# Expert weights of a mixture-of-experts step in 2 MB transfers into pairs of ring slots

## The edit

An expert's 12 transfers of 1 MB become 6 of 2 MB. Each fills two neighbouring slots with 16 KB contiguous per partition, from 16 KB contiguous in HBM: two gate chunks (0 and 2, or 4 and 6), two up chunks (1 and 3, or 5 and 7), or two down chunks. TensorE's order of work stays; it waits for the pair that holds a chunk, and a pair is refilled when both its chunks have been used. Twelve slots serve the experts in six pairs; slot 12 is no longer refilled. Partition p now holds rows 4p to 4p+3 of w_down instead of rows p, 128+p, 256+p and 384+p, and the columns of the hidden activations are transposed in the same order. The waits ahead of the first transfers and of the w_pg tiles follow the pairs.

```diff
--- before.py
+++ after.py
@@ -35,7 +35,6 @@
 CH_IN = 32
 CH_PLE = 2
 CH_EXP = 12
-NCH = E * CH_EXP
 PG_SLOTS = 4
 MIX_ORDER = list(range(TC, KD - 1)) + list(range(TC)) + [KD - 1]
 GATE_ORDER = [k for u in range(KD // 2) for k in (u, u + KD // 2)]
@@ -64,23 +63,25 @@
 
 
 ROW_SLOTS = [4, 5, 6, 7, 12]
-PLE_SLOTS = [8, 0]
-FIRST_SLOTS = [9, 1, 10, 2, 11, 3, 8, 0]
-
-
-def chunk_slots():
-
-    out = list(FIRST_SLOTS) + list(FIRST_SLOTS) + list(ROW_SLOTS)
-    while len(out) < NCH:
-        out.append(out[len(out) - NS])
+PLE_SLOTS = [8, 9]
+N_PAIR = E * CH_EXP // 2
+PAIR_EXP = CH_EXP // 2
+FIRST_PAIRS = [0, 2, 10, 8]
+
+
+def pair_slots():
+
+    out = FIRST_PAIRS + FIRST_PAIRS + ROW_SLOTS[0:4:2]
+    while len(out) < N_PAIR:
+        out.append(out[len(out) - 6])
     return out
 
 
-CHUNK_SLOT = chunk_slots()
-PG_LO = CHUNK_SLOT[NCH - 13:NCH - 9]
-PG_HI = CHUNK_SLOT[NCH - 9:NCH - 5]
-Y_SLOTS = sorted(CHUNK_SLOT[NCH - 5:NCH - 2])
-FING_SLOT = CHUNK_SLOT[NCH - 2]
+PAIR_SLOT = pair_slots()
+PG_LO = [PAIR_SLOT[N_PAIR - 6], PAIR_SLOT[N_PAIR - 6] + 1, PAIR_SLOT[N_PAIR - 5], PAIR_SLOT[N_PAIR - 5] + 1]
+PG_HI = [PAIR_SLOT[N_PAIR - 4], PAIR_SLOT[N_PAIR - 4] + 1, PAIR_SLOT[N_PAIR - 3], PAIR_SLOT[N_PAIR - 3] + 1]
+Y_SLOTS = sorted([PAIR_SLOT[N_PAIR - 2], PAIR_SLOT[N_PAIR - 2] + 1, PAIR_SLOT[N_PAIR - 1]])
+FING_SLOT = PAIR_SLOT[N_PAIR - 1] + 1
 
 
 def landed_counts():
@@ -89,7 +90,7 @@
     loads = [(("in", n), n % NS_IN, 2 if n < CH_IN // 2 else 1) for n in range(CH_IN)]
     loads += [(("tile", t), 8 + t % PG_SLOTS, 1) for t in range(KD)]
     loads += [(("ple", k), PLE_SLOTS[k], 1) for k in range(CH_PLE)]
-    loads += [(("exp", g), CHUNK_SLOT[g], 1) for g in range(NCH)]
+    loads += [(("exp", g), PAIR_SLOT[g], 1) for g in range(N_PAIR)]
     loads += [(("tile", KD + t), PG_LO[t % PG_SLOTS], 1) for t in range(KD)]
     for key, s, n in loads:
         value[s] += 16 * n
@@ -421,18 +422,28 @@
         s, value = LANDED[kind, n]
         return slot_loaded[s], value
 
-    def used_chunk(g):
-
-        e, j = divmod(g, CH_EXP)
-        return PARTS * e + (j // 2 if j < 8 else j - 4) + 1
+    def pair_of(j):
+
+        if j < 8:
+            return j // 4 * 2 + j % 2, j // 2 % 2
+        return 4 + (j - 8) // 2, j % 2
+
+    def used_pair(g):
+
+        e, d = divmod(g, PAIR_EXP)
+        return PARTS * e + (2, 2, 4, 4, 6, 8)[d]
 
     gate_v = a["w_gate"].rearrange("l e (p k) f -> p (l e) (k f)", k=KD)
     up_v = a["w_up"].rearrange("l e (p k) f -> p (l e) (k f)", k=KD)
-
-    def expert_view(e, j):
-        if j < 8:
-            return (gate_v, up_v)[j % 2][:, bass.ds(e, 1), j // 2 * D:(j // 2 + 1) * D]
-        return a["w_down"].rearrange("l e (t p) d -> t p (l e) d", p=P)[j - 8, :, bass.ds(e, 1), :]
+    down_v = a["w_down"].rearrange("l e (p t) d -> p (l e) (t d)", t=4)
+
+    def pair_view(e, d):
+        half = d // 2 if d < 4 else d - 4
+        v = down_v if d >= 4 else (gate_v, up_v)[d % 2]
+        return v[:, bass.ds(e, 1), half * 2 * D:(half + 1) * 2 * D]
+
+    def pair_dst(s):
+        return ring[:, s:s + 2, :].rearrange("p s c -> p (s c)").unsqueeze(1)
 
 
     @block.sync
@@ -474,24 +485,26 @@
                 sp.wait_ge(acc_full, CT_OUT + t - PG_SLOTS + 1)
             load_tile(t)
         for k in range(CH_PLE):
-            sp.wait_ge(acc_full, CT_OUT + 12 + 1)
+            sp.wait_ge(acc_full, CT_OUT + 12 + k + 1)
             sp.dma_start(ring[:, PLE_SLOTS[k], :], a["w_ple"].rearrange("l (k p) c -> p (l k) c", p=P)[:, k, :])\
                 .then_inc(slot_loaded[PLE_SLOTS[k]], 16)
 
-        for g in range(NCH):
-            s = CHUNK_SLOT[g]
-            if g < 6:
-                sp.wait_ge(acc_full, CT_OUT + 13 + g // 2 + 1)
+        for g in range(N_PAIR):
+            s = PAIR_SLOT[g]
+            if g == 0:
+                sp.wait_ge(acc_full, CT_OUT + 14)
+            elif g < 3:
+                sp.wait_ge(acc_full, CT_OUT + 16)
+            elif g == 3:
+                sp.wait_ge(acc_full, CT_PG)
             elif g < 8:
-                sp.wait_ge(acc_full, CT_PG)
-            elif g < 16:
-                sp.wait_ge(main["used"], used_chunk(g - 8))
-            elif g < 16 + len(ROW_SLOTS):
+                sp.wait_ge(main["used"], used_pair(g - 4))
+            elif g < 10:
                 sp.wait_ge(gath_full, 2 * KD)
             else:
-                sp.wait_ge(main["used"], used_chunk(g - NS))
-            e, j = divmod(g, CH_EXP)
-            sp.dma_start(ring[:, s:s + 1, :], expert_view(e, j)).then_inc(slot_loaded[s], 16)
+                sp.wait_ge(main["used"], used_pair(g - 6))
+            e, d = divmod(g, PAIR_EXP)
+            sp.dma_start(pair_dst(s), pair_view(e, d)).then_inc(slot_loaded[s], 16)
 
         sp.wait_ge(table_out, 16)
         n_over = sp.value_load(offs[0:1, 40:41], min_val=0, max_val=MAX_OVER)
@@ -500,12 +513,12 @@
             with sp.Fori(0, n_over) as i:
                 e = sp.value_load(ov_dram[bass.ds(i, 1), 0:1], min_val=0, max_val=E - 1)
                 sp.wait_ge(over_free, i + 1)
-                for j in range(CH_EXP):
-                    sp.dma_start(ring[:, j:j + 1, :], expert_view(e, j)).then_inc(over_loaded, 16)
+                for d in range(PAIR_EXP):
+                    sp.dma_start(pair_dst(2 * d), pair_view(e, d)).then_inc(over_loaded, 16)
         sp.wait_ge(extra_done, 1)
         for t in range(KD):
             if t < PG_SLOTS:
-                sp.wait_ge(main["used"], used_chunk(NCH - 13 + t))
+                sp.wait_ge(main["used"], used_pair(N_PAIR - 6))
             else:
                 sp.wait_ge(acc_full, CT_PG + t - PG_SLOTS + 1)
             load_tile(KD + t)
@@ -955,7 +968,7 @@
                 turn_slots()
             pe.wait_ge(sems["gated"], e + 1)
             for t in range(4):
-                mm = pe.matmul(ps[:, 1, t * WIN:(t + 1) * WIN], sgl[WIN:2 * WIN, t * P:(t + 1) * P],
+                mm = pe.matmul(ps[:, 1, t * WIN:(t + 1) * WIN], sgl[WIN:2 * WIN, :].rearrange("w (p t) -> w t p", t=4)[:, t, :],
                                ident[WIN:2 * WIN, WIN:2 * WIN], start=True, stop=True)
             mm.then_inc(sems["turned"], 1)
             if sems is main and e == 0:
@@ -993,8 +1006,12 @@
 
             if e:
                 pe.wait_ge(main["windows"], e)
-            expert(e, main, window, lambda j: ring[:, CHUNK_SLOT[CH_EXP * e + j], :],
-                   lambda j: pe.wait_ge(*landed("exp", CH_EXP * e + j)), between, gap)
+            def weights(j):
+                d, half = pair_of(j)
+                return ring[:, PAIR_SLOT[PAIR_EXP * e + d] + half, :]
+
+            expert(e, main, window, weights, lambda j: pe.wait_ge(*landed("exp", PAIR_EXP * e + pair_of(j)[0])),
+                   between, gap)
 
         for e in range(E):
             main_expert(e)
@@ -1007,11 +1024,12 @@
 
                 def over_wait(j):
                     if j == 0:
-                        pe.wait_ge(over_loaded, 16 * CH_EXP * (i + 1))
+                        pe.wait_ge(over_loaded, 16 * PAIR_EXP * (i + 1))
 
                 pe.wait_ge(over_free, i + 1)
                 pe.wait_ge(extra["windows"], i + 1)
-                expert(i, extra, lambda k: xwin[:, 0, k, :], lambda j: ring[:, j, :], over_wait, lambda j: None, lambda part: None)
+                expert(i, extra, lambda k: xwin[:, 0, k, :],
+                       lambda j: ring[:, 2 * pair_of(j)[0] + pair_of(j)[1], :], over_wait, lambda j: None, lambda part: None)
                 pe.wait_ge(extra["evac"], 2 * i + 2)
                 pe.wait_ge(extra["sel_ready"], i + 1)
                 for u in range(UNITS):
```

## The computation

```python
# D_MODEL 2048, N_EXPERTS 32, D_EXPERT 512, TOP_K 2
for grp in range(N_GROUPS):
    sl = slice(grp * EXPERTS_PER_GROUP, (grp + 1) * EXPERTS_PER_GROUP)
    hid = silu(einsum('nd,edf->nef', xt, w_gate[sl])) * einsum('nd,edf->nef', xt, w_up[sl])
    out = out + einsum('nef,efd->nd', hid * combine[:, sl, None], w_down[sl])
```

## Baseline

| | |
|---|---|
| median of 3 runs | 1544.65 us (1544.58 to 1548.73) |
| profiled execution, its time | 1546.77 us |
| its span | 1544.8 us |
| PE busy | 1426.0 us (92%) |
| DVE / ACT / POOL busy | 633.8 / 238.8 / 128.2 us |
| mean granted TensorE clock | 0.986 |
| moved | 482.67 MB, mean 312 GB/s |
| chain that ended last | PE 46%, DMA 43% |
| gate, up and down transfers | 128 each of 1024 KB, 26.0 to 26.4 us from issue to landing |

### Profiler output for the unedited kernel

The page is one execution under the profiler, slowest core; times in us unless marked ns, Lnnn a source line. Parts: engine busy times, 40 slices in busy tenths (PEclk is TensorE's granted clock), DMA queues, the critical chain, the costliest instruction groups (busy, mean ns, idle before and its releaser), DMA issues.

```text
span 1544.8 us, 18186 instructions
## 1 busy us (share of the span) xinstructions
PE 1426.0 (92%) x7555; PEld 814.2 (53%) x7555; DVE 633.8 (41%) x1233; ACT 238.8 (15%) x387; POOL 128.2 (8%) x113
## 2 busy tenths in 40 slices
PE   6999998999999999989999989999999899988996
PEld 4888887788865333333333333333333333335895
DVE  4698743654463323223222322322232232227565
ACT  4100155533310000000000000000000000005433
POOL 2000000133100000000000000000000000003232
PEclk9999999999999999999999999999999999999998
DMA  9935340254559999999999999999999999995551
GB/s 286 276 139 207 117 110 1 62 142 136 220 206 384 421 421 421 422 420 421 421 421 421 421 421 420 421 421 421 421 422 420 420 422 420 421 417 165 150 162 57
DMA packets 149853, 482.67 MB, mean 312 GB/s; under 512 B 8313, under 2 KB 90785, under 8 KB 99682
## 3 DMA queue, kind: packets, MB, share of 16 engines
q1 hardware_dynamic: 148426, 475.46, 78.8%
q0 software_dynamic: 912, 2.89, 0.7%
q10 hardware_dynamic: 432, 3.15, 0.5%
HBM read 479.06 MB, written 3.42 MB: 312 GB/s over the span
## 4 chain that ended last, share of the span: by engine, by line
PE 46%; DMA 43%; DVE 5%; ACT 4%; issue 1%; POOL 1%; DVEq 0%; ACTq 0%; SPq 0%; POOLq 0%
DMA ring<-in_w_up_dram 42%; PE ps L654 15%; PE ps L948 13%; PE ps L970 3%; PE ps L782 2%; PE ps L784 2%; PE ps L783 2%; ACT ring_r L1118 2%; DVE ring_r L1437 2%; PE ps L912 1%; POOL acc L554 1%; PE ps L630 1%; DVE zt L1731 1%; PE ps L668 1%; PE ps L803 1%
## 5 line engine op out<-in xcount | busy, mean ns | idle before, releaser
L948 PE MATMUL ps<-ring,xwin 128*64 128x512 f32 x1984 | 456.2, 600 | 62.9 <-DMA ring<-in_w_up_dram 62.8
L1665 DVE TENSOR_TENSOR hT<-hT,ps 128x528 f32<-128x528 f32 x256 | 171.5, 701 | 380.2 <-PE ps L912 378.9
L948 PEld LDWEIGHTS ps<-ring,xwin 128*64 128x64 f32 x1984 | 152.9, 137 | 320.2 <-issue 320.2
L654 PE MATMUL ps<-xT,ring 128*128 128x264 f32 x1024 | 233.1, 390 | 0.0
L970 PE MATMUL ps<-ring,hid 128*64 128x512 f32 x1024 | 228.5, 599 | 0.0
L654 PEld LDWEIGHTS ps<-xT,ring 128*128 128x128 f32 x1024 | 196.4, 192 | 34.1
L912 PE MATMUL ps<-sel,ysb 64*128 64x264 f32 x1024 | 162.7, 418 | 1.5 <-DVE ysb L1657 0.8
L912 PEld LDWEIGHTS ps<-sel,ysb 64*128 64x128 f32 x1024 | 87.2, 185 | 114.1 <-issue 100.8
L970 PEld LDWEIGHTS ps<-ring,hid 128*64 128x64 f32 x1024 | 71.0, 137 | 140.3 <-issue 129.6
L1213 ACT ACTIVATE sgl<-ps 64x512 f32<-64x512 f32 x32 | 18.8, 588 | 571.8 <-PE ps L948 571.8
L598 POOL COPY xwin<-xTs 128x1024 f32 x31 | 32.4, 1046 | 844.3 <-PE ps L948 824.5
(11 more groups left out here) (323 smaller groups left out, 1220.0 us busy)
## 6 DMA issues: line engine op xcount, KB each, us to landing
ring<-in_w_gate_dram SPq DMA_DIRECT2D x128, 1024.0 KB, 26.4
ring<-in_w_up_dram SPq DMA_DIRECT2D x128, 1024.0 KB, 26.0
ring<-in_w_down_dram SPq DMA_DIRECT2D x128, 1024.0 KB, 26.4
ring<-in_w_in_dram SPq DMA_DIRECT2D x32, 512.0 KB, 8.8
ring<-in_w_in_dram SPq DMA_DIRECT2D x16, 1024.0 KB, 7.8
ring<-in_w_out_dram SPq DMA_DIRECT2D x16, 1024.0 KB, 5.9
ring<-in_w_pg_dram SPq DMA_DIRECT2D x16, 1024.0 KB, 6.0
ring<-in_w_ple_dram SPq DMA_DIRECT2D x2, 1024.0 KB, 6.2
```

What stands on the lines that cost most here:

```text
L654: mm = pe.matmul(ps[:, n % 3, 0:TOK], w, rhs[:, k, :], start=(k == 0), stop=(k == kt - 1))
L948: mm = pe.matmul(ps[part * WIN:(part + 1) * WIN, 0, :], window(k), weights(2 * j + part)[:, kk * F:(kk + 1) * F], start=(k == 0), stop=(k ...
L1665: dve.tensor_tensor(pair, pair, ps[:, b:b + 2, 0:TOK], ALU.add).then_inc(sems["added"], 1)
```

## On the chip

The edit hardly moved the run time (-0.27%).

| | before | changed |
|---|---|---|
| median of 20 runs | 1547.01 us | 1542.43 us (1539.15 to 1546.82) |
| ratio | | 0.9973, interval 0.9967 to 0.9980 |
| profiled execution, its time (span) | 1546.77 us (1544.8) | 1543.78 us (1541.8) |
| PE busy | 1426.0 us | 1460.2 us |
| mean granted TensorE clock | 0.986 | 0.980 |

The kernel became 0.27% faster, 4.6 us. The median of the kernel before was 1544.65 us over its first three runs, and 1547.01 us over twenty. Further down, one of the ten runs with the last expert's second pairs split was slow, 1687.12 us at a mean granted clock of 0.837, and no ratio uses it (the other nine have a median of 1541.09 us).

A forecast was written before the change was run, and what follows sets the result against it. The prediction took the expert stage to be bound by its weight transfers. From 1544.65 us, -13 (rate), +2.5 (start) and +4.3 (tail) gave 1538.5 us, range 1522 to 1553.

The forecast's parts named there:

- Bound of the stage: Expert stage: weight transfers bound it, 29.8 us per expert against TensorE's 27.07 us, so a faster stream shortens it.
- Rate: Weight stream: some 20 ns fixed per packet would make 16 KB packets 3.3% faster; 40% of that taken, -13 us.
- the strided transpose operand costs nothing visible: TensorE's transposes of the hidden activations: reading columns with a stride was claimed to add no visible time.
- Tail: Last expert: in pairs, both last steps wait for the last up landing, one step more with its unit products, +4.3 us.
- Start: Stage's first refills: stream restarts one step (3.6 us) later, partly absorbed by idling; small gap possible near 490 us; +2.5 us.
- The other side: Weight stream: memory or ports limit it to 421 GB/s, leaving only start and tail, 1551.5 us; slower was given 0.24.

## Looking back

### Why the prediction was right in direction and too high in size

The forecast was 1538.5 us, 0.40% under the 1544.65 us known then, with 0.58 on faster by over 0.3%. Measured: 1542.43 us, 0.27% under the kernel before (ratio 0.9973, 0.9967 to 0.9980). The time fell inside the range, but the likeliest outcome was named wrongly: the gain is under 0.3%, if narrowly (0.20 to 0.33% by the interval). Of the 3.9 us between 1538.5 and 1542.43 us, 2.4 are the kernel before, which took that much longer over twenty runs than over three; the change's own gain was 1.6 us smaller than forecast.

**The main cause.** Packets of 16 KB instead of 8 KB raised the stream that bounds the expert stage from 421 to 428 GB/s, worth about 14.5 us. With all else of the change kept and each 16 KB taken as two 8 KB pieces, the rate was again 421 GB/s and the time 0.92% (14 us) above the changed kernel. Some 9 to 10 us of it were given back in the profiled execution, 5.2 at the end of the expert stage and 3.9 to 4.7 at its start, which leaves about 5 of the 14.5 us; the medians differ by 4.6 us.

**Bound of the stage.** That the weight stream bounds it, and that a faster stream is worth its time, held: experts came 29.36 us apart instead of 29.83 us for the most part.

**Rate.** A fixed cost per packet was read from two stretches at 20 ns, and 40% of the gain that it gives was taken, put at 13 us (40% of 3.3% of 936 us is 12.3 us); 14.5 us came. The two distances give the cost directly: an expert's 12 MB are 1536 packets of 8 KB, each 29.83 x 16 / 1536 us = 310.7 ns, or 768 of 16 KB, each 611.7 ns; twice the first less the second is 10 ns. So the reading was twice too high, and the 40%, for which no row was given, brought it near by luck. The trace of the kernel before had the better row. From 40 to 80 us its stream was full only in the middle:

```profile
48.00:68.00 20.00, 20.00 (x91) 17.07 (x91) 11.63 (x39) 1.19 (x3) 0.00 (x0) 1.00 1.10 348
```

At 348 GB/s (the last number) a packet of 1 KB takes 1024 B x 16 / 348 GB/s = 47 ns. The line through 47 ns and the 311 ns of an 8 KB packet has about 9 ns fixed, and 16 KB packets would by it run at 428 GB/s, 1.6% faster: an estimate, and what was measured. With the DMA shares of the two rows (1.10 and 1.01) counted in, the same working gives 14 ns and 2.3%, still under the 3.3% read from the mixed stretch. The Trainium skill, page "DMA: Bandwidth & Descriptors", section "Why small descriptors are slow (HBM only)", names a fixed cost per packet too, of about 3 cycles. Taken at the 850 MHz of the fabric that its section "Where 436 GB/s comes from" has, that is 3.5 ns and by estimate a gain of 0.6%; here it was 1.6%, and the measurement decides.

**The step that failed: "the strided transpose operand costs nothing visible".** The weight load of the transposes went from 187 to 324 ns and TensorE's work per expert from 27.07 to 28.02 us. With the columns put in order by ScalarE and VectorE instead, the load was 187 ns again and the kernel took 1539.29 us (ratio 0.9950), 3.6 us less than the changed kernel: a gain of 0.50%, which would have been the outcome named likeliest. In a second pair of kernels, both with the last expert's gate and up chunks loaded singly, the same repair took the time from 1539.98 to 1535.95 us, 4.0 us. Of this, 0.95 us is the last expert's own. Where the stream is the bound the longer work is hidden, as 28.02 us is still less than 29.36, and the rest appears at the start, where TensorE's pace frees the slots. How much of that is the stride itself is not settled: the first expert's down product took 9.7 to 9.8 us in all five profiled kernels with the stride, where the granted clock fell to the lower level, and 7.02, 8.71 and 8.80 us in the three without (the clock fell in the last two). The Trainium skill, page "SBUF — State Buffer", section "Door 1: The DMA port swizzle (why `[64,N]` ≈ `[32,N]`)", says that SBUF has lines of 16 bytes and that each access that crosses to a new line pays a penalty. Four f32 elements are 16 bytes, so with a step of four every access is in a new line. The trace agrees in that each load took 137 ns longer; no other step was tried, so it does not show that the line is the cause.

**Tail.** 4.3 us were forecast, 5.2 measured: from the last landing to the last down product 12.25 us against 7.06. The difference is the stride's 0.95 us. The picture behind the term, a last expert that only waits for its landings, was too simple, though: loading the last expert's gate and up chunks singly gave 1.5 us of stage only, as TensorE then paces the last two experts at 28.02 us each. With the contiguous transposes as well the kernel took 1535.95 us (ratio 0.9928).

**Start.** 2.5 us were forecast, 3.9 measured by the stream's idle share and 4.7 by its bytes. The restart one step later and a gap near 490 us were both there: the first refill was issued 7.06 us after the stage's first product instead of 3.70, and the stream ran at shares of 0.54 and 0.66 in 484 to 488 and 496 to 500 us. The cause was put on coarse releases and on a ring with one slot fewer. With the first refills split into 1 MB transfers the restart was early again, but over the first 90 us of the stage the stream moved 366 GB/s, against 365 in the changed kernel and 381 in the kernel before, and the stage was 0.3 us shorter. With contiguous transposes it moved 384 GB/s in the execution in which the granted clock did not fall, and 371 in one in which it did. So each of the late releases, the missing slot and TensorE's pace can have a part here, and their shares stay open; no run gave back the slot.

**The other side.** "16 KB packets stream at the same 421 GB/s" would have ended at 1551.5 us, 0.4% slower; the changed kernel with its 16 KB taken as two pieces of 8 KB streamed at 421 GB/s and measured 0.65% slower than the kernel before. The rival was ruled out by the measured 428 GB/s, and its price was too low by the stride (0.95 us of the tail's 5.2) and by the start.

### What to carry to other kernels

Where a stream of weights bounds a stage, look at the packet, the contiguous run in HBM above all, before the size of the transfer: 2 MB transfers of 8 KB packets gained nothing, 16 KB packets 1.6%. Coarser transfers cost at both ends of a stream. At the end it is the late landing, so small units belong into the last experts, though they give back no more than TensorE's own pace leaves (1.5 us of stage here with the slower transposes). At the start, small units alone gave back 0.3 us of stage; count the slots that can be refilled there too. To read a fixed cost per packet, take a stretch in which the stream is full from end to end. When a new layout needs a permutation, put it on an engine with slack, and give a price to an operand that TensorE loads with a stride.

### What the runs showed of the hardware

- A TensorE weight load of 64x128 f32 with columns four elements apart took 324 ns against 187 ns.
- ScalarE (64x512 f32, 588 ns) and VectorE (692 ns) read PSUM with a step of four elements at the speed of contiguous reads.
- A packet costs about 10 ns beyond its bytes at 8 to 16 KB (310.7 and 611.7 ns), and the number of transfers (192 of 2 MB or 384 of 1 MB) made no difference to the rate, 421 GB/s with packets of 8 KB.
- The mean granted clock was 0.977 to 0.984 in the runs of the changed kernel, where TensorE was busier, 0.973 to 0.986 in the fast runs of the other kernels with the stride, and 0.985 to 0.990 in the fourteen runs with contiguous transposes. Falls of the granted clock to the lower level (1.2 of 2.4 GHz) lengthened single down products from 7.02 to between 8.7 and 9.8 us, which counts where TensorE sets the pace. That they explain the scatter of the times was not tested.
